# Splitting and turning the operands of neighbourhood attention inside the projection, and running its three head pairs as one list

### What does this kernel compute?

```
z = modulate(rms_norm(x)) @ w_in               # 1024 -> 2832 columns, split among A, B, C
A: qA, kA, vA   6 query heads, 2 key/value heads of 64; q and k normed per head and turned by position
                softmax(q k^T / 8) v over all latents and 128 cached context keys
B: mLSTM        4 heads, 64x64 state, forwards and backwards, with gates and a running maximum;
                its output is normed and multiplied by sigmoid(output gate) * out_norm
C: qC, kC, vC   6 heads; each token sees a window of 8 rows x 16 columns with a bias from a table
                by relative offset, and 128 cached context keys, in one softmax
y = x + gate * rms_norm(concat(A, B, C) @ w_out);  then the same with a squared-ReLU MLP
```

### Which lines change?

- In `project`, C's pieces come in the order values, keys, queries per pair. ScalarE evicts them into strip order; for keys and queries VectorE subtracts to get the low half (`lower`), and TensorE's `free` waits for that too. Query weights are scaled by 1/8 on POOL (`scale_query`) instead of the queries at eviction. V is turned to rows (three groups of three transposes after each V piece), the prompt's keys once per pair; C's context keys are turned and split at jobs 3, 6 and 9, A's keys at jobs 46, 49, 52 and 55. All of it goes to DRAM as high and low halves.
- The output gate is done per token tile within C's jobs; small stores go earlier; the gate's store and the last piece's two stores count on `late_stores`, awaited in `mixer_a`.
- The gate table moves: its steps come six to eleven jobs earlier.
- `mixer_a`'s first block turns and splits queries only, and POOL also clears C's first low operand. In attention SyncE loads C's first set of split operands, and POOL masks its tables.
- `mixer_c()` is one section with 54 units in one list. SyncE loads pair 1's set at its start, then B's columns and the stabiliser; pair 2's set into the first set's place when nine outputs are out, then three pieces of `w_ada`; then, after 18 outputs, B's rows, states and gate.
- `mixer_b` has no load block; its ring's rows are cleared at the head of POOL's stream and loaded at the sixth piece.

The diff, cut to its core (buffers, eviction's details and removed blocks are left out):

```diff
-                AT_TURN, AT_ENDS, AT_LIMITS, AT_COLUMNS = 39, 42, 44, 52
-                AT_LOG, AT_EXP, AT_SIGMOID = 36, 48, 53
+                AT_TURN, AT_ENDS, AT_LIMITS, AT_COLUMNS = 32, 34, 36, 41
+                AT_LOG, AT_EXP, AT_SIGMOID = 30, 38, C_FIRST
...
+            def load_c(sp, pair, loaded, tables_loaded):
+                q, kh, kl, v, tables = c_sets[pair]
                 for j in range(2):
+                    sp.dma_start(tables[:, j, :], I["bias_tables"][l, 2 * pair + j]).then_inc(tables_loaded, 16)
                 for j in range(2):
+                    sp.dma_start(q[half(j), j].bitcast(F32), c_q_dram[pair, 0, half(j)]).then_inc(loaded, 16)
+                    sp.dma_start(q[half(1 - j), j].bitcast(F32), c_q_dram[pair, 1, half(j)]).then_inc(loaded, 16)
+                    for i in range(2):
+                        sp.dma_start(kh[half(i), j].bitcast(F32), c_k_dram[pair, 0, half(j)]).then_inc(loaded, 16)
+                    sp.dma_start(kl[half(j), j].bitcast(F32), c_k_dram[pair, 1, half(j)]).then_inc(loaded, 16)
+                sp.dma_start(v[:, 0:NT, :], c_v_dram[pair]).then_inc(loaded, 16)
+                sp.dma_start(v[:, CTX_SLOT, :], I["cache_v_nbhd"][l, :, pair * P:(pair + 1) * P]).then_inc(loaded, 16)
...
+                        if units[i]["first"] and units[i]["of"]:
+                            if units[i]["of"] == 1:
+                                pe.wait_ge(sem("c_low_cleared"), 1)
+                            pe.wait_ge(sem(f"c_loaded{units[i]['of']}"), C_LOADS)
...
+                                    sp.wait_ge(sem("p_lowered"), split_jobs.index(first_job[p]) + 3)
+                                    to = c_k_dram[pair, :, :, 0:TOK] if c % 3 == 1 else c_q_dram[pair]
+                                    last = late_stores if p + 1 == len(pieces) else stored
+                                    for a in range(2):
+                                        sp.dma_start(to[a], strips_r[:, (c + 1) % 2, a, :].bitcast(F32)).then_inc(last, 16)
...
+                            sp.wait_ge(sem("b_output_gate"), NT)
+                            sp.dma_start(og_dram.rearrange("p (t n) -> p t n", t=NT), OG[:, :, 0:256]).then_inc(late_stores, 16)
                             store_piece(len(pieces) - 1)
...
                             def free(q):
                                 if q >= 4:
                                     pe.wait_ge(sem("p_evicted"), q - 3)
+                                if q - 4 in split_jobs:
+                                    pe.wait_ge(sem("p_lowered"), split_jobs.index(q - 4) + 1)
...
+                                slot = w_raw[:, p % 3, :]
+                                pool_step(pool.tensor_scalar(slot, slot, SCALE, None, ALU.mult))
+                                pool.sem_inc(sem("p_w_scaled"), 1)
...
+                            def lower(q):
+                                _, p, n = jobs[q]
+                                c = p - NA - NB
+                                dve.wait_ge(sem("p_evicted"), q + 1)
+                                high = list(in_strips(strips_r[:, (c + 1) % 2, 0, :], bank(q, CW), n))
+                                low = list(in_strips(strips_r[:, (c + 1) % 2, 1, :], bank(q, CW), n))
+                                for (h, f), (t, _) in zip(high, low):
+                                    a = dve.tensor_tensor(t, f, h.bitcast(F32), ALU.subtract)
+                                a.then_inc(sem("p_lowered"), 1)
+
+                            def output_gate(t):
+                                o = OG[:, t, 0:256]
+                                dve.wait_ge(sem("b_sigmoid_exp"), t + 1)
+                                dve_step(dve.tensor_scalar(o, o, 1.0, None, ALU.add))
+                                dve_step(dve.reciprocal(o, o))
+                                dve_step(dve.tensor_tensor(o, o, gn, ALU.mult))
+                                dve.sem_inc(sem("b_output_gate"), 1)
...
+                                if q in split_jobs:
+                                    lower(q)
+                                if AT_SIGMOID < q <= AT_SIGMOID + NT:
+                                    output_gate(q - AT_SIGMOID - 1)
+                                if q in AT_KEYS:
...
+                        @block.sync
+                        def _(sp):
+                            sp.wait_ge(late_stores, 48 * (l + 1))
...
+                            clear_low(pool, c_sets[1][2])
+                            pool.sem_inc(sem("c_low_cleared"), 1)
+                            pool_step(pool.memset(m_rows, 0.0))
+                            pool.sem_inc(sem("m_rows_cleared"), 1)
+                            pool_step(pool.memset(b_kT[HD:P, :, 0, :], 0.0))
+                            pool_step(pool.memset(b_kT[0:HD, :, 1, :], 0.0))
+                            for pair in (1, 2):
+                                pool.wait_ge(sem(f"c_tables_loaded{pair}"), C_TABLE_LOADS)
+                                mask_tables(pool, pair, sem(f"c_tables_ready{pair}"))
+                            pool.wait_ge(out_done, 18)
+                            pool_step(pool.memset(b_state, 0.0))
+                            pool.sem_inc(sem("b_state_cleared"), 1)
+                            pool_step(pool.memset(b_state_p, 0.0))
+                            pool_step(pool.memset(b_V[:, :, :, HD:VA], 1.0))
...
+                            load_c(sp, 1, sem("c_loaded1"), sem("c_tables_loaded1"))
...
+                            sp.wait_ge(out_done, 9)
+                            load_c(sp, 2, sem("c_loaded2"), sem("c_tables_loaded2"))
...
+                            sp.wait_ge(out_done, 18)
+                            sp.dma_start(b_K, b_k_dram).then_inc(sem("b_loaded"), 16)
+                            sp.dma_start(b_V[:, :, :, 0:HD], b_v_dram.rearrange("p t (h d) -> p t h d", d=HD)).then_inc(sem("b_loaded"), 16)
...
```

502 lines of the change are left out of this document (285 added, 217 removed).

### What does the profiler show before the change?

One profiled execution on the slowest core, in us unless ns is written; L12 is line 12 of the kernel. 1 busy time (PEld: TensorE's weight loads), 2 busy tenths in 40 slices (PEclk: granted clock), 3 DMA queues, 4 the chain that ended last, 5 costly groups with the idle time before them and its releaser, 6 DMA issues. The chain is left out here.

```text
span 3583.3 us, 50811 instructions
## 1 busy us (share of the span) xinstructions
PE 3233.3 (90%) x19786; PEld 2878.9 (80%) x19786; DVE 1360.8 (38%) x2295; ACT 1573.6 (44%) x2982; POOL 1507.8 (42%) x878
## 2 busy tenths in 40 slices
PE   4999698777999999999979987976878999999998
PEld 2999587666789989989969986865757899999997
DVE  3132466756541141141124226666656212212212
ACT  4222455634554454454432216555435444444443
POOL 1341001215765565565545210011267555655654
PEclk6999798888999999999989998988989999999999
DMA  5132101265544444444431321013535444444443
GB/s 197 45 89 70 71 1 39 79 217 193 175 129 126 145 135 127 141 136 124 145 91 47 91 74 43 1 41 111 211 112 178 128 124 143 145 126 145 142 129 112
DMA packets 351294, 409.78 MB, mean 114 GB/s; under 512 B 34048, under 2 KB 287504, under 8 KB 350544
## 3 DMA queue, kind: packets, MB, share of 16 engines
q1 hardware_dynamic: 350912, 406.40, 35.8%
q10 hardware_dynamic: 144, 0.13, 0.0%
HBM read 363.76 MB, written 42.71 MB: 113 GB/s over the span
## 5 line engine op out<-in xcount | busy, mean ns | idle before, releaser
L2180 POOL TENSOR_TENSOR w_lo<-w_raw,w_hi 128x1024 fp32r<-128x1024 f32 x432 | 1052.8, 2438 | 730.3 <-ACT w_hi L2101 730.2
L2101 ACT CAST w_hi<-w_raw 128x1024 fp32r<-128x1024 f32 x432 | 453.1, 1049 | 920.7 <-PE ps L2051 547.3
L2210 DVE TENSOR_TENSOR u_lo<-mix,u_hi 128x384 fp32r<-128x384 f32 x192 | 265.6, 1384 | 1204.8 <-ACT u_hi L2112 1204.8
L2049 PE MATMUL ps<-h_hi,w_hi 128*128 128x384 f32 x1536 | 518.9, 338 | 2.5 <-ACT mix L2108 2.5
L2051 PE MATMUL ps<-h_hi,w_lo 128*128 128x384 f32 x1536 | 518.1, 337 | 0.0
L2050 PE MATMUL ps<-h_lo,w_hi 128*128 128x384 f32 x1536 | 517.3, 337 | 0.0
L2066 PE MATMUL ps<-w_hi,u_hi 128*128 128x512 f32 x1152 | 456.7, 396 | 0.0
L2068 PE MATMUL ps<-w_hi,u_lo 128*128 128x512 f32 x1152 | 456.1, 396 | 0.0
L2067 PE MATMUL ps<-w_lo,u_hi 128*128 128x512 f32 x1152 | 455.4, 395 | 0.0
L1093 PE MATMUL ps<-h_hi,p_w_hi 128*128 128x384 f32 x960 | 329.8, 344 | 21.9 <-POOL p_w_lo L1240 21.9
L1094 PE MATMUL ps<-h_lo,p_w_hi 128*128 128x384 f32 x960 | 324.3, 338 | 0.0
(11 more groups left out here) (280 smaller groups left out, 5549.4 us busy)
## 6 DMA issues: line engine op xcount, KB each, us to landing
w_raw<-in_w_ffn_up SPq DMA_DIRECT2D x192, 512.0 KB, 4.0
w_raw<-in_w_ffn_down SPq DMA_DIRECT2D x192, 512.0 KB, 3.3
ring<-in_w_ada SPq DMA_DIRECT2D x80, 512.0 KB, 5.9
w_raw<-in_w_in SPq DMA_DIRECT2D x34, 512.0 KB, 3.9
out_y_sample<-x SPq DMA_DIRECT2D x32, 512.0 KB, 2.9
w_raw<-in_w_out SPq DMA_DIRECT2D x30, 512.0 KB, 3.5
x<-out_y_sample SPq DMA_DIRECT2D x24, 512.0 KB, 4.8
c_columns<-p_rotary_work SPq DMA_DIRECT2D x18, 576.0 KB, 2.8
```

Of the source, the lines that this page charges most:

```text
L2049: pe.matmul(ps[:, 6, 0:CW], wh[:, k, :], hi[:, k, cc], start=(k == 0), stop=False)
L2101: act.copy(w_hi[:, i % 3, :], raw[:, i % 3, :]).then_inc(sem("piece_hi"), 1)
L2180: pool.tensor_tensor(w_lo[:, i % 3, :], raw[:, i % 3, :], w_hi[:, i % 3, :].bitcast(F32), ALU.subtract).then_inc(sem("piece_lo"), 1)
L2210: dve.tensor_tensor(u_lo[:, j % 2, m, :], square[:, i % 2, :], u_hi[:, j % 2, m, :].bitcast(F32), ALU.subtract).then_inc(sem("m_u_lo"), 1)
```

### How fast was the old version?

| what | value |
|---|---|
| time, median of 3 runs | 3590.76 us (3589.23 to 3592.53) |
| profiled execution | 3585.06 us |
| its span | 3583.3 us |
| mean granted TensorE clock | 0.945 |
| projection, layer 0 | 82.5 to 373.4 us |
| A's setup and A, layer 0 | 383.6 to 597.2 us |
| C, layer 0 | 597.2 to 732.7 us |
| B, layer 0, with the gap ahead of it | 732.7 to 863.2 us |

### Did it help?

The edit saved 3.5% of the run time.

The changed kernel takes 3463.17 us (median of four runs, 3457.57 to 3469.23) against 3589.99 us for the kernel before on the same chip: a ratio of 0.9647, 95% interval 0.9626 to 0.9667. The forecast was 3443 us in a range of 3425 to 3482. The direction and the range held, the forecast's own narrower range (3429 to 3458) did not; 127 us went where 147 had been counted. The rest of this document asks where the missing 20 us are.

What follows compares the result with a forecast made beforehand. Barriers, with loads and splits ahead of them, were taken to idle TensorE between stages. Layer terms of −73.4 and −73.9 us, together −147.3, took 3585.1 to 3437.8, plus 5.7 to the median: 3443 us, range 3425 to 3482.

Steps and rivals of the forecast that it cites:

- 1, behind the projection: Between projection and A: the wait for the last stores goes, leaving 3.1 us; −7.0 and −8.1 us by layer.
- 2, A's setup: In A's setup: without key splitting, 22.4 us falls to 12.2; −10.2 us per layer.
- 3, A's end to B's start: All of C and its two changes: 155.5 us becomes 94; −61.5 and −60.9 us by layer.
- 4, B's first matmuls: At B's start: TensorE comes warm, so the first matmul groups run at full clock; −1.7 us per layer.
- 5, projection: In the projection: extra transposes 5.0 us plus small waits, +7.0 us per layer, bounds 4 and 19.
- two rivals at 3467: Pair loads making TensorE wait longer (chance 0.13), or late evictions binding the projection (0.08); 3467 us each.
- part 5's small waits of 0.8 and 1.2: In the projection: 0.8 us for the gates' early exponential, 1.2 for V's third group awaiting a copy.
- Part 3, the pairs: In C: three pairs in a row take 84.5 us, the first starting cold at 29.3, the others 27.6 each.
- Part 3 (a), pair 2's wait: In C: half-height loads land at 57 us, needed at 53.3; a stall of about 4 us, bounds 0 and 12.
- Part 3 (b), POOL beside VectorE: In C: POOL's masks and clears slow VectorE's copies; 2 us per layer, bounds 0 and 8.
- So I count nothing: Before B: K, V, sixteen state transfers and gate need 17 of 22 us left, so no cost.
- the loads decide: Rival in C: slower half-height loads make both pairs wait, 12 instead of 4 us per layer; 3467 us, chance 0.13.

Runs made afterwards that it cites:

- the control: The changed kernel itself, unaltered, run again on the same chip: 3463.58 us, ratio 0.9641 to the kernel before.
- blocks: C's 54 units cut into three sections of 18 with a barrier after each, against the changed kernel: 3445.56 us, ratio 0.9598.
- the last version: Changed kernel with pair 2's loads released by scores, B's columns behind them, merged states first, gate before V, quartered masks, later gates: 3426.25 us, ratio 0.9543.

### Why was the prediction right, and where it was short?

The terms, measured against before, layer 0 / layer 1:

| part | forecast | measured | short by |
|---|---|---|---|
| 1, behind the projection | −7.0 / −8.1 | −6.4 / −6.8 | 1.9 |
| 2, A's setup | −10.2 / −10.2 | −9.8 / −9.8 | 0.8 |
| 3, A's end to B's start | −61.5 / −60.9 | −56.4 / −56.25 | 9.75 |
| 4, B's first matmuls | −1.7 / −1.7 | 0 / 0 | 3.4 |
| 5, projection | +7.0 / +7.0 | +7.3 / +7.9 | 1.2 |
| elsewhere | 0 | +2.8 | 2.8 |

The last column adds up to the 19.85 us that are missing ("elsewhere" is what the other rows leave). One trace before and one after stand behind it: the control's has 97.4 and 96.8 us from the start of A's last matmul to B's first, where the one used here has 99.4 and 99.0, so 2 us in a row of a layer are within what executions differ by. So:

- **That the range held was in part luck.** It had been stretched to take in two rivals at 3467, whose mechanisms did not come; the measured 3463 lies 5 us above the forecast's own range.
- **Parts 1, 2 and 5 were right** in mechanism and nearly in size; part 5's small waits of 0.8 and 1.2 came out at 1.0 and 0.9, and taking the first away gave 1.2 us. In part 1 the wait was taken from another section's start, 3.1; it is 3.70 and 4.47.
- **Part 3, the pairs, was right:** no barrier within C costs anything, pair 1 doesn't wait, and in layer 0 the first pair is not cold as I had it (clock 1.00 from 589.7 on), which gave some us back; in layer 1 it is (0.59 from 2295.41 to 2299.57).
- **Part 3 (a), pair 2's wait, was the right wait and too small:** 5.17 and 7.09 us against 4 (4.28 and 3.95 in the control's execution). Counted from C's start I had pair 2's loads released at 35.5 us, landed at 57 and needed at 53.3. In layer 0 they were released at 626.88 − 589.71 = 37.2, as VectorE takes the next pair's units first, and landed at 649.62 − 589.71 = 59.9 (22.7 later for 21.5); they were needed at 54.7. What I left out entirely is that TensorE restarts at half its clock, 1.2 GHz: the stretch behind the wait,

```profile
649.60:653.76 4.16, 4.14 (x27) 3.50 (x28) 1.64 (x6) 1.36 (x6) 0.00 (x0) 0.50 0.49 193
```

  was at 0.50 for 4.16 us, which is half of that, 2.1 us, on top.
- **Part 3 (b), POOL beside VectorE:** 2.0 us of wait and 1.6 of clock in layer 0, nothing in layer 1, against 2 in each: right as a sum (3.6 of 4), by the masks, and by luck, since the control lost 0.64 and 1.21 us of waiting. One reading there was wrong: the trace of before has a mask beside a VectorE operation with two SBUF inputs, in the setup of C's first pair. Timelines of VectorE and POOL:

```profile
605.15 3.95 DVE L588 TENSOR_TENSOR c_kT_low<-ring,c_kT_high 64x1152 fp32r<-64x1152 f32 x1
```
```profile
603.88 4.00 POOL L1507 TENSOR_TENSOR ring<-ring,rows_at_lo 128x1280 f32<-128x1280 f32 x1
```

  The like subtraction just before took 1.47 us; this one ends 1.2 us behind the mask, so it was held until the mask was done: the pair that the prediction says the trace does not have. It does not bear on the sum: in C after the change it is a copy that the masks hold.
- **"So I count nothing" for B's operands was the step that failed**, and it took part 4 with it. I asked whether their bytes fit into the time left and did not ask how long SyncE takes to issue them. The trace of before had shown it: in C's last pair two small transfers, behind B's columns, keys and rows (4.7 MB), held SyncE for 13.87 us, where TensorE did not need it:

```profile
707.10 13.87 SPq L332 DMA_DIRECT2D rows_at_lo<-stabiliser_rows  x2
```

  In the changed kernel the first state transfer held SyncE for 7.01 us and the gate was issued at 679.83, 2 us before TensorE ran dry:

```profile
662.30 7.01 SPq L1728 DMA_DIRECT2D b_first<-in_state_C  x1
...
679.83 1.62 SPq L1730 DMA_DIRECT2D b_first<-b_output_gate  x1
```

  The waits of 5.46 and 4.01 against 1.9 are 5.7 us, B's first matmuls at the low clock the 3.4 of part 4. Putting the states first gave both back.
- **The change's own idea, one list, was not what paid.** With the splitting in the projection and the loads ahead of time, blocks come within a few us of it; as it stands the list, with its late release, is slower than they are, by 18 us in the medians (3463.58 against 3445.56) and 15 by the ratios. Blocks with the last version's edits were not run.

Of the rivals, "the loads decide" is the nearest (3467 for the measured 3463), but not by its mechanism: pair 1 never waited, and half-height transfers ran at the rate of B's keys. Two small readings of the prediction are off and change nothing: the clock ahead of B is 0.57 in the earlier trace rows, not 0.56, and loads slower by a quarter are late by 1.4 and 9.1 us, not 1.5 and 9.4. What remains open: the 2.8 us in other stages were not pursued. Pair 2's wait, in all seven traces with these loads and their order, was 4.2 to 5.2 us in layer 0 and 6.2 to 8.4 in layer 1, but 3.95 and 4.89 in the two layers 1 in which TensorE had lost 1.2 and 1.6 us beside pair 2's masks just before; why it is longer there was not pursued.
